# Gate and up weights of the swiglu phases loaded in eight column groups instead of four

### What does this kernel compute?

```python
D_MODEL = 1024; SEQ = 4096; D_FF = 2816

def rmsnorm(x, w):
    xf = x.astype(jnp.float32)
    y = xf * lax.rsqrt(jnp.mean(xf * xf, axis=-1, keepdims=True) + EPS)
    return (y * w.astype(jnp.float32)).astype(x.dtype)

def swiglu(x, w_gu, w_down):
    g, u = jnp.split(x @ w_gu, 2, axis=-1)
    return (jax.nn.silu(g) * u) @ w_down
...
    h = h + 0.5 * swiglu(rmsnorm(h, ffn1_norm[layer]), ffn1_wgu[layer], ffn1_wd[layer])
    ...  # the mixer
    h = h + 0.5 * swiglu(rmsnorm(h, ffn2_norm[layer]), ffn2_wgu[layer], ffn2_wd[layer])
```

### What does the change do?

The 22 column blocks are split into eight groups of 1, 2, 2, 3, 3, 3, 4 and 4 blocks instead of four of 2, 4, 8 and 8. Each group is still two transfers, gate and up, but both count up one semaphore, and TensorE waits for both with one wait. The transfers of the down weights stay three and stay behind those of gate and up.

```diff
-    FG = [(0, 2), (2, 6), (6, 14), (14, 22)]
+    FG = [(0, 1), (1, 3), (3, 5), (5, 8), (8, 11), (11, 14), (14, 18), (18, 22)]
...
-        s.wgu = [[cm.sem("wgu%d%s" % (i, n)) for n in "gu"] for i in range(4)]
+        s.wgu = [cm.sem("wgu%d" % i) for i in range(8)]
...
         for i, (f0, f1) in enumerate(self.FG):
             for part in range(2):
                 c0 = part * DFF + f0 * 128
                 c1 = part * DFF + f1 * 128
                 pool.dma_start(out=self.wgu[:, :, c0:c1],
-                               in_=self.wgu_v[:, :, c0:c1]).then_inc(s.wgu[i][part], 16)
+                               in_=self.wgu_v[:, :, c0:c1]).then_inc(s.wgu[i], 16)
...
                         if f == f0:
-                            pe.wait_ge(s.wgu[i][0], 16 * (q + 1))
-                            pe.wait_ge(s.wgu[i][1], 16 * (q + 1))
+                            pe.wait_ge(s.wgu[i], 32 * (q + 1))
```

### Where does the old version spend its time?

How to read it: one execution, slowest core, us unless ns; L and a number is a source line. 1 busy time by engine, 2 the same in 40 slices (tenths; PEclk the granted TensorE clock), 3 DMA queues, 4 the chain that set the end, 5 groups by cost and what they waited for, 6 DMA issues and landing times. The chain is left out here.

```text
span 6166.4 us, 75794 instructions; the slowest of 8 cores (6142.6 to 6166.4 us)
## 1 busy us (share of the span) xinstructions
PE 5140.0 (83%) x26208; PEld 2419.7 (39%) x26208; DVE 1949.6 (32%) x3398; ACT 1673.3 (27%) x3414; POOL 882.9 (14%) x904
## 2 busy tenths in 40 slices
PE   7999993899996999997999999245455456999999
PEld 3444441444443444443444444022222222444444
DVE  1222220555552222221122221245555552222222
ACT  2121110343432112111121220254555542212221
POOL 0000002334341000000000000223333332000000
PEclk9999997999998999998999999667777777999999
DMA  8211107221217221113611111511111107311111
GB/s 154 72 45 48 72 31 98 89 74 62 81 49 143 68 76 48 42 69 78 131 42 57 67 42 45 89 35 42 42 45 49 38 35 145 74 56 64 45 42 48
DMA packets 179669, 405.37 MB, mean 66 GB/s; under 512 B 47668, under 2 KB 68172, under 8 KB 179296
## 3 DMA queue, kind: packets, MB, share of 16 engines
q1 hardware_dynamic: 104272, 316.00, 15.1%
q0 software_dynamic: 75024, 84.52, 9.7%
HBM read 384.24 MB, written 100.66 MB: 79 GB/s over the span
## 5 line engine op out<-in xcount | busy, mean ns | idle before, releaser
L281 PE MATMUL PA<-xnT,wgu_f 128*128 128x512 bf16 x5632 | 1350.8, 383 | 50.5 <-DMA wgu_f<-ffn_wgu 43.5
L287 PE MATMUL PB<-xnT,wgu_f 128*128 128x512 bf16 x5632 | 1337.6, 380 | 0.0
L308 PE MATMUL PC<-wd_f,hT_f 128*128 128x512 bf16 x5632 | 1224.1, 380 | 9.1 <-DMA wd_f<-ffn_wd 9.1
L326 ACT ACTIVATE sil_f<-PA 128x512 f32<-128x512 f32 x704 | 419.6, 596 | 2592.4 <-PE PA L281 2592.1
L355 DVE TENSOR_TENSOR hT_f<-sil_f,PB 128x512 bf16<-128x512 f32 x704 | 484.3, 688 | 1833.5 <-PE PB L287 1803.3
L281 PEld LDWEIGHTS PA<-xnT,wgu_f 128*128 128x128 bf16 x5632 | 550.2, 99 | 701.6 <-issue 74.4
L287 PEld LDWEIGHTS PB<-xnT,wgu_f 128*128 128x128 bf16 x5632 | 553.5, 98 | 673.0 <-issue 15.1
L308 PEld LDWEIGHTS PC<-wd_f,hT_f 128*128 128x128 bf16 x5632 | 551.5, 98 | 677.1 <-issue 15.4
L120 PE MATMUL PD<-ident,xnt 128*128 128x128 bf16 x1536 | 138.8, 243 | 684.8 <-ACT xnt L113 351.6
L107 POOL TENSOR_TENSOR rstd<-ms,nhalf 128x1 f32<-128x1 f32 x192 | 104.9, 546 | 2953.3 <-DVE ms L101 2953.1
L372 DVE SCALAR_TENSOR_TENSOR xres<-PC,xres 128x512 f32<-128x512 f32 x256 | 177.0, 692 | 963.8 <-PE PC L308 963.6
(11 more groups left out here) (296 smaller groups left out, 4649.5 us busy)
## 6 DMA issues: line engine op xcount, KB each, us to landing
hA<-xres SPq DMA_DIRECT2D x96, 512.0 KB, 2.6
xld<-hA SPq DMA_DIRECT2D x96, 512.0 KB, 4.3
xres<-hA SPq DMA_DIRECT2D x96, 512.0 KB, 3.6
wgu_f<-ffn_wgu POOLq DMA_DIRECT2D x16, 2048.0 KB, 69.1
hB<-xres SPq DMA_DIRECT2D x64, 512.0 KB, 2.9
xld<-hB SPq DMA_DIRECT2D x64, 512.0 KB, 4.1
xres<-hB SPq DMA_DIRECT2D x64, 512.0 KB, 3.3
xld<-x SPq DMA_DIRECT2D x32, 512.0 KB, 5.7
```

The lines of the kernel that those rows point to most:

```text
L281: ins = pe.matmul(pg, self.wgu[:, k, f * 128:(f + 1) * 128], xnT[:, k, :], start=(k == 0), stop=(k == 7))
L287: ins = pe.matmul(pu, self.wgu[:, k, DFF + f * 128:DFF + (f + 1) * 128], xnT[:, k, :], start=(k == 0), stop=(k == 7))
L308: ins = pe.matmul(cm.Q[4 + dh], self.hT[:, f, j * 128:(j + 1) * 128], self.wd[:, f, dh * 512:(dh + 1) * 512], start=(f == 0), stop=(f == N ...
L326: act.activation(self.sil[f % 2][:, :], cm.Q[f % 2], AF.Silu).then_inc(s.sil, 1)
```

### How fast was the old version?

| | |
|---|---|
| time, median of 3 runs | 6165.84 us (6156.91 to 6271.02) |
| the profiled execution | 6168.02 us, span 6166.4 us |
| TensorE busy | 5140.0 us, 83% |
| VectorE, ScalarE, GpSimd busy | 32%, 27%, 14% |
| gate and up matmuls (L281, L287) | 1350.8 and 1337.6 us |
| down matmuls (L308) | 1224.1 us |
| wgu_f, one transfer of 512, 1024, 2048 KB: issue to landing | median 13.8, 31.8, 69.1 us |
| wd_f, one transfer of 1792, 2048 KB: issue to landing | median 115.1, 100.9 us |

### What was predicted before the run?

The down weights' landing behind all gate/up weights on queue 0 was taken to bound each swiglu phase's first tile. Four phases of 13.5 us add 54 to 6166, 6220 us; predicted 6219 us, 8 times in 10 between 6185 and 6245.

### What happened to the run time?

The edit hardly moved the run time (+0.37%).

The change made the kernel slower by a third of a per cent: the ratio of after to before is 1.0037, 95% interval 1.0022 to 1.0051, some 23 us on 6166 us. The lowest times are 6166.47 us after and 6145.36 us before. The profiled execution took 6178.2 us.

A forecast was written before the change was run, and what follows sets the result against it.

The forecast's parts named there:

- The cause: First tile of each swiglu phase: down weights, last on queue 0, set the down product's start; 8192 more packets delay them 13.5 us.
- The waits for gate/up weights are no gain: Mid-phase TensorE waits, 43.5 us in all phases: without them TensorE only reaches the down weights earlier, so nothing is gained.
- The late start is hidden: GpSimd's eight more transfers of 0.9 us start TensorE some 7 us later; done at about 122, down weights at about 145.
- The cost of a packet: Queue 0: about 0.026 us fixed per packet plus 0.092 us per 1000 bytes; 512 more per engine cost 13.5 us a phase.
- The strongest way to the other side: Packets' fixed part overlaps in flight, costing no throughput; down weights land as before, time 6160 to 6166 us.

### Why the prediction had the direction and the cause, and missed the size

**The cause.** Gate/up and down weights come in on one DMA queue, the down weights last, and in each of the four swiglu phases TensorE waits last for the down weights. Cutting the gate/up weights into eight column groups makes their rows shorter and doubles the packets (one for each row) of that load, 8192 to 16384 a phase, for the same bytes, and the down weights land later. This is the main cause of the slowdown of a third of a per cent. Both kernels were traced once more in a second session: the down product started 6.5, 6.9, 5.6 and 4.5 us later in the four phases, 23.5 us in all, and the time was 1.0034 (1.0020 to 1.0048) of before on 6167 us, which makes 21 us. With the transfers of before cut in two along the contraction rows, which gives the eight additional transfers but no additional packet, the down product started 0.4, 0.9, -0.2 and -1.2 us later than before: nothing is left of the loss. With a like number of packets added to the down weights instead, these landed 5.5 us later in the first phase. More packets and shorter rows come together here, as the bytes are the same; no run tells one from the other.

**The waits for gate/up weights are no gain: right.** The forecast was that TensorE, without its waits for gate/up columns in the middle of a phase, would only reach the down weights earlier. These waits fell from 43.5 us to none, while the waits for the down weights rose from 9.1 to 30.8 us and those at the start for normalized rows by 37 us. A wait that isn't the last one of its stage gives nothing back when it goes.

**The late start is hidden: right, though mis-sized.** GpSimd issues all weight transfers before it computes the roots of the first row norms, which TensorE's first operands need. The prediction took 7 us for the issue of eight more transfers. It was 11 us, because GpSimd was also held up for 4.24 us before it could issue the last two transfers of down weights. It stayed hidden: TensorE was through its 22 blocks at 124.9 us (122 forecast) and waited 11.55 us for the down weights, which landed at 136.45 us and not at 145. With the first two roots computed between the transfers TensorE started 8 to 11 us earlier, waited 6.5 to 9.1 us longer for the down weights, and the time was 1.0029 (1.0012 to 1.0045) of before.

**The cost of a packet: the step that failed.** The prediction drew a line through the durations of two sizes of packets (0.075 us for 528 bytes, 0.206 us for 1956 bytes), took its fixed part, 0.026 us (0.0265 before rounding), and multiplied by 512 packets an engine: 13.5 us a phase, 54 us in all, time 6220 us. The measured ratio makes 23 us, less than half. By the traces of the second session it is 23.5 us over four phases, that is 23.5 / 4 / 512 = 0.0115 us a packet; by the first pair of traces, 10.5 / 4 / 512 = 0.005 us. The durations themselves rose nearly as computed, from 135.7 to 147.6 us an engine over the first 136 us, 11.9 us, while the landing on that core moved by 6.1 us. But the shares of the two queues then add up to 108.5% of the window: packets overlap on an engine, so a part of what a small packet's record lasts runs beside its neighbours'. The sign stood in the trace before the change. Queue 0 took 93.7% of the engines' time in 4 to 16 us, and the other queue, in the same stretch of the same core:

```profile
q1 hardware_dynamic: 1132, 0.54, 17.8%
```

That is 111.5%. In the first phase 512 to 528 packets more on an engine cost 10.4 to 12.7 ns each in the second session and 8.4 ns (4.3 / 512) in the first. The Trainium skill, "DMA: Bandwidth & Descriptors", section "Measured (HBM→SBUF, 128 partitions, SWDGE, issued from GpSimd)", puts the floor of 0.67 us of a 4 KB transfer down to 64 packets at about 10.5 ns each. That divides by all packets of a small transfer, and the prices here are per packet on one of 16 engines, so the likeness of the figures confirms nothing, and no run here shows the page's.

**The strongest way to the other side** had been that the fixed part overlaps and costs nothing. The overlap was there, and it hid rather more than half of the fixed part (0.0115 of 0.026 us was paid in the second session, 0.005 in the first), but not all. What sets the part that is paid wasn't tried.

**A small term left out.** The longer wait before the down product was followed by more matmuls at the lower granted clock. From the start of the down product to the next tile it took 40.2, 38.8, 39.0 and 39.3 us before and 40.1, 40.1, 40.0 and 40.2 us with the change in the second session, 3.1 us in all. With the 23.5 us this makes 26.6 of the 27.3 us by which the mean spans of the eight cores differ there. In the first phase the granted clock of core 5 was 0.86 in 128 to 140 us before, with a wait of 3.66 us ahead of the down product, and 0.56 in 134 to 146 us with the change, with a wait of 12.41 us. On the other hand the eight matmuls behind the former waits for gate/up columns, which took 3.57 us instead of 1.89, are sped up by the change; that is hidden as those waits were.

**What stays open.** The pair of traces of the first comparison shows a down product that starts 10.5 us later over the four phases, the pair of the second session 23.5 us, for the same two kernels; the kernel before differs little (512.0 and 511.8 us summed over the four phases), the change does (522.3 and 535.2 us). The ratios, 1.0037 and 1.0034, agree. So for the first comparison the traces show the cause, and only about half of its size; why wasn't tried.

### What carries over to other kernels?

When a load is cut finer to be used sooner, look at what stands behind it on the same queue and waits last: finer groups are paid there if they make shorter rows. A cut along a dimension that leaves the rows whole (here the contraction rows) cost nothing, though here it doesn't let TensorE use a column group earlier; moving the last load forward wasn't tried. And take the price of packets from landing times or from a stretch's throughput, not from their durations, once the shares of the queues add up to more than 100%.

### What did the runs show of the hardware that I had not expected?

- **GpSimd is held up when much is queued, and packets count, not transfers.** With the change the eighteenth transfer of the first phase was issued 4.24 us after the seventeenth had been (5.33 us on core 5 in the second session), when 16384 gate/up and 1024 down packets had been issued; in the two traces there was such a pause, of 0.35 to 6.71 us, in 61 of 64 phases (eight cores, four phases, two traces). With the same 19 transfers and half the gate/up packets, 11008 in all, there was none in 64. With the down weights in quarters GpSimd was held up on core 5 for 6.39 and 5.40 us, with 18 and 19 transfers, or 17664 and 18560 packets, issued. With the first two roots computed between the transfers of the change it was still held up, for 8.24 us in the first phase of core 5. What follows on GpSimd's program, here the roots of the first norms, waits with it.
- **The cost of issuing follows the packets too:** 0.88 us for a transfer of 1024 packets (14.03 / 16) and 0.74 us for one of 512 (11.89 / 16).
- **The same kernel differs between sessions in where its loads land:** the change's first down product started 133.5 us after its first transfer in one session and 137.1 us in the other, as means over the eight cores; before the change 129.2 and 130.6 us. Whether that is the chip isn't on record.
